# A decoder layer on eight cores: moved weight requests, row transposes and a split final scaling

### Which function is being tuned?

```python
def decoder_layer(x, ...):
    h = rms_norm(x, g_mix)
    z = h @ w_in                                   # 2048 x 10752
    u = glu[..., :1024] * sigmoid(glu[..., 1024:]) # glu = z[..., :2048] + b_glu
    q, k, v = rope(...), rope(...), z[...]         # 3 groups x 4 heads x 128
    gate_conv, gate_attn = sigmoid(z[..., o4:o5]), sigmoid(z[..., o5:])
    conv_out = silu(layer_norm(depthwise_conv31(u))) @ w_pw + b_pw
    attn_out = o_att @ w_o_att                     # dilated window attention, groups mixed
    x = x + (gate_conv * conv_out + gate_attn * attn_out) @ w_out
    hf = rms_norm(x, g_ffn)
    return x + (silu(hf @ w_gate) * (hf @ w_up)) @ w_down
# the layer's output then goes through rms_norm(x, g_final); the last 30 rows of u,
# and the new keys and values, are outputs too
```

### Which lines change?

The `v_pass` of the last group no longer asks for the next weights (the third gate weights); role B asks for them after the first mix weights. Role A does the same with the request that followed its last GLU phase. In role B's GLU the read-back of phase 0 moves to phase 1, and the row transposes move from the middle of a tile to its end, in two banks. The last tile's final scaling is split over two engines into a new tile `y7`, with the weight `gbc` multiplied in earlier. In role A some layer norm work moves by a tile, sample keys are held back three slots and not two, and sample values may be fetched earlier.

```diff
-    def v_pass(g, first, slot, mid=nothing):
+    def v_pass(g, first, slot, mid=nothing, keep=False):
...
-        done(('p', O3 + 512 * g))
+        if not keep:
+            done(('p', O3 + 512 * g))
...
     def rows_out(n):
-        S.op('pe', lambda e: e.transpose(out=PS[6][0:NR, 0:128], in_=u2[n % 2][...], identity=identf))
+        rk = PS[6 + n % 2] if H else PS[6]
+        S.op('pe', lambda e: e.transpose(out=rk[0:NR, 0:128], in_=u2[n % 2][...], identity=identf))
...
                 for ti, n4 in seq:          # glu, ph == 0, role B
                     half(ph, ti, n4)
-                    give_back()
                     mm(ti, n4, 1, 6 + n4)
...
-            done(('glu', ph))
+            if H or ph < 3:
+                done(('glu', ph))
...
-            ks['hold'] = 2 if g else 0
+            ks['hold'] = 3 if g else 0
...
-            while ... and have[bat[vs['load']][0]]:
+            while ... and (have[bat[vs['load']][0]] or (have[0] and bat[vs['load']][1] is not None)):
...
-        def half(ph, ti, n4):               # role B
-            flush()
-
         def slot(ph, ti, n4):
+            if ti == 0 and (n4 == 0 or ph == 3):
+                flush()
+                flush()
...
-        glu(pre, mid, slot, half)
+        glu(pre, mid, slot, nothing)
...
         def slot_q0(j):
-            if j < 2:
+            if j == 1:
+                flush()
                 flush()
...
-            tail = v_pass(g, tail, nothing)
+            tail = v_pass(g, tail, nothing, keep=g == 2)
...
         w2_load(0)                          # role B, after gate(0), tail(), prompt_recip()
         w2_load(1)
+        done(('p', O3 + 1024))
         gate(1)
...
         w2_load(0)                          # role A, after gate(2), conv_all(7)
         w2_load(1)
+        done(('glu', 3))
...
         if not H and it == 0:
+            ln_apply(1, range(3, 6))
+        if not H and it == 1:
             stats_of(2)
-            ln_apply(1, range(3, 5))
-        if not H and it == 1:
-            ln_apply(1, range(5, 8))
+            ln_apply(1, range(6, 8))
...
+    y7 = af(P, 2048, 'y7')
+    def gm(j):
+        S.op('dve', lambda e: e.tensor_tensor(out=col(y7, j), in0=col(xacc[7], j), in1=col(gbc, j), op=ALU.mult))
...
     def piece(j):
         late(7)(j)
         S.op('act', lambda e: e.activation(out=junk[...], in_=xacc[7][...], func=AF.Square, accum_out=...))
+        if j == 0:
+            gm(0)
...
+    gm(1)
     S.op('dve', lambda e: e.tensor_reduce(out=stt[:, 7:8], in_=stt[:, 10:14], axis=AX.X, op=ALU.add))
     r7 = stat(stt[:, 7:8], 7)
-    for j in range(4):
-        x_ = xacc[7][:, 512 * j:512 * j + 512]
-        S.op('dve', lambda e: e.scalar_tensor_tensor(out=x_, in0=x_, scalar=r7, in1=gbc[...], op0=ALU.mult, op1=ALU.mult))
-        S.dma('sp' if j % 2 else 'act', io['y'][896:1024, 512 * j:512 * j + 512], x_)
+    gm(2)
+    for j in (0, 1):
+        S.op('act', lambda e: e.activation(out=col(y7, j), in_=col(y7, j), func=AF.Copy, scale=r7))
+        S.dma('act', col(io['y'][896:1024, :], j), col(y7, j))
+    S.op('dve', lambda e: e.scalar_tensor_tensor(out=col(y7, 3), in0=col(xacc[7], 3), scalar=r7, in1=col(gbc, 3), op0=ALU.mult, op1=ALU.mult))
+    S.dma('sp', col(io['y'][896:1024, :], 3), col(y7, 3))
+    S.op('dve', lambda e: e.tensor_scalar(out=col(y7, 2), in0=col(y7, 2), scalar1=r7, scalar2=None, op0=ALU.mult))
+    S.dma('sp', col(io['y'][896:1024, :], 2), col(y7, 2))
```

More of the change, by code:

```diff
@@ L781, in rows_out @@
         rb_ = rowb[n % 2][0:NR, :]
-        S.op('pe', lambda e: e.transpose(out=PS[6][0:NR, 0:128], in_=u2[n % 2][:, TGG[2][1] - NR:TGG[2][1]], identity=identf))
+        rk = PS[6 + n % 2] if H else PS[6]
+        S.op('pe', lambda e: e.transpose(out=rk[0:NR, 0:128], in_=u2[n % 2][:, TGG[2][1] - NR:TGG[2][1]], identity=identf))
         if not H:
@@ L787, in rows_out @@
             S.op('act', lambda e: e.copy(out=c_[:, :, 0:30], in_=PS[6][:, 128:368].rearrange("p (s r) -> p s r", r=30)))
-        S.op('act', lambda e: e.copy(out=rb_, in_=PS[6][0:NR, 0:128]))
+        S.op('act', lambda e: e.copy(out=rb_, in_=rk[0:NR, 0:128]))
         if H:
@@ L1019, in vfetch @@
         def vfetch():
-            while vs['load'] < len(bat) and vs['load'] <= vs['mm'] + 5 and have[bat[vs['load']][0]]:
+            while vs['load'] < len(bat) and vs['load'] <= vs['mm'] + 5 and (have[bat[vs['load']][0]] or (have[0] and bat[vs['load']][1] is not None)):
                 g, ss, ii = bat[vs['load']]
@@ L1669, in late, with col @@
         return lambda j: put(t - 1) if j == 1 and t else None
+    y7 = af(P, 2048, 'y7')
+    def col(ap, j):
+        return ap[:, 512 * j:512 * j + 512]
+    def gm(j):
+        S.op('dve', lambda e: e.tensor_tensor(out=col(y7, j), in0=col(xacc[7], j), in1=col(gbc, j), op=ALU.mult))
     def piece(j):
@@ L1682, in emit_role @@
                 S.dma('sp', io['ys'].rearrange("i (p j c) -> j i p c", p=2, j=4)[j], v3(xs8[32 * j:32 * j + 32, :], 2))
+    gm(1)
     S.op('dve', lambda e: e.tensor_reduce(out=stt[:, 7:8], in_=stt[:, 10:14], axis=AX.X, op=ALU.add))
     r7 = stat(stt[:, 7:8], 7)
-    for j in range(4):
-        x_ = xacc[7][:, 512 * j:512 * j + 512]
-        S.op('dve', lambda e: e.scalar_tensor_tensor(out=x_, in0=x_, scalar=r7, in1=gbc[:, 512 * j:512 * j + 512], op0=ALU.mult, op1=ALU.mult))
-        S.dma('sp' if j % 2 else 'act', io['y'][896:1024, 512 * j:512 * j + 512], x_)
+    gm(2)
[6 more added lines that the diff above has]
+    S.dma('sp', col(io['y'][896:1024, :], 2), col(y7, 2))
     S.drain('sp')
```

### What did one profiled run look like?

The page is one execution under the profiler, slowest core; times in us unless marked ns, Lnnn a source line. Parts: engine busy times, 40 slices in busy tenths (PEclk is TensorE's granted clock), DMA queues, the critical chain, the costliest instruction groups (busy, mean ns, idle before and its releaser), DMA issues.

```text
span 1973.1 us, 26814 instructions; the slowest of 8 cores (1954.7 to 1973.1 us)
## 1 busy us (share of the span) xinstructions
PE 1914.1 (97%) x10223; PEld 951.2 (48%) x10223; DVE 643.8 (33%) x1032; ACT 400.1 (20%) x641; POOL 128.6 (7%) x135
## 2 busy tenths in 40 slices
PE   4889999999999999999999999999999999999997
PEld 3555545555665344444444444444444444444443
DVE  4334372333321222222243504234152341414026
ACT  4555244122233112211032000000000000000013
POOL 0100000000001010010000000000000000000000
PEclk8989999999999999999999999999999999999999
DMA  8986634433445897566868897775876578664503
GB/s 220 191 213 153 124 51 75 68 65 55 75 75 62 149 116 97 101 109 135 222 80 149 128 150 128 136 114 113 150 128 123 112 128 148 96 109 68 91 17 155
DMA packets 204873, 230.78 MB, mean 117 GB/s; under 512 B 5069, under 2 KB 184253, under 8 KB 199745
## 3 DMA queue, kind: packets, MB, share of 16 engines
q0 software_dynamic: 185904, 127.93, 48.9%
q1 hardware_dynamic: 17010, 56.67, 9.1%
q10 hardware_dynamic: 1824, 44.37, 7.6%
HBM read 339.37 MB, written 61.35 MB: 203 GB/s over the span
## 4 chain that ended last, share of the span: by engine, by line
PE 93%; DMA 4%; DVE 1%; ACT 1%; issue 1%; SPq 0%; POOL 0%; DVEq 0%; POOLq 0%; ACTq 0%
PE ps L202 93%; DMA bb<-w_pw 2%; DMA bW<-w_in 1%; DMA ubd<-bubb 1%; DVE bhb L202 1%; ACT bjunk L202 1%; DMA bxb<-xown 0%; DVE bxacc L202 0%; DVE bdgc L202 0%; ACT bstats L202 0%; SPq L223 0%; POOL bW L223 0%; DVE bu L202 0%; POOLq L236 0%; ACT L202 0%
## 5 line engine op out<-in xcount | busy, mean ns | idle before, releaser
L202 PE MATMUL ps<-bmixT,bHW 128*128 128x512 bf16 x2816 | 609.6, 379 | 0.0
L202 PEld LDWEIGHTS ps<-bmixT,bHW 128*128 128x128 bf16 x2816 | 275.5, 98 | 331.8
L202 PE MATMUL ps<-bhT,bW 128*128 128x512 bf16 (+2 forms) x1792 | 353.4, 358 | 5.3 <-DVE bubb L202 4.8
L202 PE MATMUL ps<-bW,bhT 128*128 128x512 bf16 x1568 | 355.0, 379 | 0.0
L202 PE MATMUL ps<-bHW,baq 128*128 128x512 bf16 x1408 | 305.5, 379 | 0.0
L202 PEld LDWEIGHTS ps<-bhT,bW 128*128 128x128 bf16 x1792 | 178.1, 100 | 171.9 <-issue 14.4
L202 PEld LDWEIGHTS ps<-bW,bhT 128*128 128x128 bf16 x1568 | 178.7, 117 | 138.7 <-issue 1.4
L202 DVE TENSOR_TENSOR bxacc<-ps,bxacc 128x512 f32<-128x512 f32 x320 | 220.3, 691 | 66.9 <-DVE bxacc L202 34.1
L202 DVE TENSOR_TENSOR baq<-ps,bsgb 128x512 bf16<-128x512 f32 x88 | 60.9, 692 | 542.4 <-PE ps L202 542.4
L202 PEld LDWEIGHTS ps<-bHW,baq 128*128 128x128 bf16 x1408 | 137.8, 98 | 166.1
L202 ACT ACTIVATE bsgb<-ps 128x512 f32<-128x512 f32 x88 | 52.7, 599 | 792.6 <-PE ps L202 760.8
(11 more groups left out here) (102 smaller groups left out, 974.9 us busy)
## 6 DMA issues: line engine op xcount, KB each, us to landing
bW<-w_in POOLq DMA_DIRECT2D x42, 1024.0 KB, 15.0
bHW<-w_gate POOLq DMA_DIRECT2D x22, 1024.0 KB, 10.9
bHW<-w_up POOLq DMA_DIRECT2D x22, 1024.0 KB, 17.1
bHW<-w_down POOLq DMA_DIRECT2D x22, 1024.0 KB, 15.0
bU<-ubd SPq DMA_DIRECT2D x32, 258.0 KB, 6.8
bxb<-xhalo SPq DMA_DIRECT2D x8, 1024.0 KB, 10.4
bxb<-xown SPq DMA_DIRECT2D x8, 1024.0 KB, 9.9
bxacc<-xown SPq DMA_DIRECT2D x8, 1024.0 KB, 18.0
```

Source lines behind the costliest of these rows:

```text
L202: self.q[eng].append(lambda e: getattr(e, meth)(*a, **kw).then_inc(s, 1))
```

### What were the times without the change?

| what | value |
|---|---|
| time, median of 3 runs | 1976.17 us (1973.55 to 2167.55) |
| the profiled execution: time, and span of its slowest core | 1975.49 us, 1973.1 us |
| core 1: PE, DVE, ACT, POOL busy | 97%, 33%, 20%, 7% |
| chain that ended last, by engine | PE 93%, DMA 4%, DVE 1%, ACT 1%, issue 1% |
| core 1, granted TensorE clock in 60 to 240, 240 to 620, 620 to 660, 660 to 1000 us | 0.94, 1.00, 0.91, 1.00 |

### What did the forecast say?

Role B ends the kernel and is bound by TensorE, busy 97% of the span, so only short stalls can give time. Terms 4.8 + 4.6 + 4 + 1 + 1.5, about 16 us, take 1976 to 1961 us; range 1955 to 1970.

### Did it help?

The edit saved 0.52% of the run time.

The kernel after takes 1965.61 us (median of 7 runs) against 1975.84 us before: the ratio is 0.9948, 95% interval 0.9937 to 0.996, so 10 us less, with 8 to 12 us in the interval. It lies within 2% and inside the forecast range of 1955 to 1970 us, 5 us above the forecast of 1961. (On the chip of the last two runs of this study cores 4 to 7 held a lower clock in every run, so for those two only cores 0 to 3 are compared.)

The account below looks back on a forecast made before the run.

Parts of the forecast that it names:

- five terms: Savings forecast for role B: 4.8 (ubb wait), 4.6 (mix weights), 4 (row transposes), 1 (final scaling), 1.5 us (clock).
- Role A, whose changes I count as nothing: Even cores: about 17 us of slack at the end, so only what the change does to role B counts.
- The 4.8 us wait on `ubb`: Second conv store, role B: dropping phase 0's early read-back lets it go at once; the matmuls' 4.8 us wait vanishes.
- The mix weights: 4.6 us and 1 to 2 us of clock: Last w_pw transfer, role B: asked for first, it lands before use, saving 4.6 us; the clock may return 1 to 2.
- The row transposes: some 4 us: Role B's waits for the hT copy: moved transposes cut about 1.9 us from each of two long ones, some 4 us.
- The final scaling: about 1 us: End of kernel: splitting over two engines replaces about half of four pieces, the last two taking 1.32 us; about 1 us.
- The way to slower: Third gate weights, behind four mix loads, land late and stall role B some 30 us: 1992 us; slower by over 2%: 0.02.

Follow-up runs that it names:

- the last two runs of this study: Two of role A's loads left out: kernel after with old role A, 1961.9 us; kernel before, 1965.7 us; against 1971.5 us for before (cores 0 to 3).

### Why was the prediction right, and what in it was wrong?

The forecast was 1961 us (1955 to 1970) and the kernel takes 1965.6, 10.2 us less than before in place of the forecast 15 to 16. The miss is about the size of one of its five terms, 4.8 us, that brought nothing.

**The main cause of the gain is that role B's mix stage no longer waits for its mix weights.** That stage, from the first gate matmul to the FFN, went from 381.2 to 374.4 us as the mean of the odd cores, 6.8 of the 9.9 us gained between those profiles. Two things together had made the weights late, and taking away either one takes the wait away:

- Role B's own order. With nothing changed but that role B asks for its mix weights before its next gate weights, the weights `w_pw` landed 7.2 us after their issue in place of 29.8 (medians on core 1), and the stage took 375.2 us. With this one thing taken back out of the full change it took 379.0 us.
- The loads of the neighbouring even core. With nothing of the change made, but role A's gate weights of 2 MB in that stretch left out (and a pair of mix weights that it asks for later), `w_pw` landed in 19.3 us. The stage took 374.1 us on cores 1 and 3 in place of 381.0, without a single wait of TensorE in 600 to 680 us, and the slowest of cores 0 to 3 fell from 1971.5 to 1965.7 us.

Role A's part of the change does not make this gain but keeps it. Other parts of the change bring role B to its gates 2.5 us earlier, and role A, itself 10 us faster, issues its loads some 9 us earlier (607.6 instead of 616.6 us on core 0). With role A's changes undone the stage takes 379.4 us, with waits for the attention output, and the kernel 6 us more than with them; leaving out role A's two loads then brings it back to 375.3 us (cores 1 and 3). What counts is the order in time. In the four profiled kernels that have role B's new order and all loads of role A, each odd core's stage goes by when its even neighbour issues these gate weights (each core counts from its own start):

| neighbour's load, against the first gate matmul | mix stage, us | pairs of cores |
|---|---|---|
| 7.2 to 8.8 us ahead | 374.1 | 3 |
| 3.4 us ahead | 374.3 to 375.1 | 2 |
| 0.3 to 2.1 us ahead | 375.1 to 375.8 | 3 |
| 0.2 to 2.3 us behind | 376.5 to 379.1 | 4 |
| 4.0 to 8.4 us behind | 380.9 to 382.3 | 4 |

With the old order the stage took 378.0 to 384.4 us in all 16 pairs of the four profiled kernels that have it and all loads of role A, wherever the neighbour's load fell.

That both cores' loads share something is what the Trainium skill states too, in "HBM Reference", section "Specifications (TRN2)": the two cores of a pair share the bandwidth of their HBM, and a DMA-bound change should be measured with the pair active. The trace agrees in kind: cores 0 and 1 moved 80 to 190 GB/s each while both loaded (with the new order and the old role A, 629 to 640 us), and core 1 some 190 to 220 GB/s alone (after, 630 to 636 us), though in single slices both reached some 200 at once. The page's share of some 358 GB/s per core is not tested here, since these figures count the 2-byte data that lands while the weights are read as 4-byte numbers. That the limit is the pair's HBM and not another shared part was not isolated.

Point by point:

- *"Role A, whose changes I count as nothing"* is the step that was wrong in kind, though it moved the sum little. Slack of 17 us at the end says that role A's own time doesn't count; it says nothing of when role A loads. Within the full change, role A's changes are worth about 6 us of role B's time. What they do alone was not run.
- *The 4.8 us wait on `ubb`, the conv input on its way to the store, should vanish.* It vanished, and a wait of 4.1 us on the read-back of the same data took its place, because the read-back was put behind a load of `x` that waits for a norm. This part alone made no difference (ratio 0.9997, 0.9986 to 1.0007). With the read-back issued ahead of that load, the wait of 4.1 us was gone. The forecast looked at the store that would go earlier and not at the read that would go later; the term of 4.8 us was worth nothing.
- *The mix weights: 4.6 us and 1 to 2 us of clock.* Right in place and near in size: 6.8 us in the stage. The cause given, two loads of the same core ahead in the queue, was one of two; the other is the neighbour's load, which the forecast did not see. `w_pw` was also not the only transfer that suffered: the small read-back that `oT`, the attention output, needs took 11.2 us on core 1 as a median before and 7.8 after. It goes through another queue than the weights. The Trainium skill says in "DMA: Bandwidth & Descriptors", section "Issuing engines are not separate DMA queues", that transfers of all issuing engines run on the same 16 DMA engines and interleave; no run here tests that by itself, since role B's own weight loads were in flight beside the read-back in each. What the runs show is the neighbour's share: the median on core 1 was 11.7 us where, with the new order and the old role A, the loads of both roles fell together, and 8.1 us in the kernel before with role A's loads left out.
- *The row transposes: some 4 us.* The two long waits on the copy to `hT` in their bank went from 2.8 to 0.9 us each, as forecast. Two other waits of 1.8 to 1.9 us came up in their place, on a sigmoid and on the read-back; but the granted clock in 120 to 200 us rose from 0.96 to 1.00, which the forecast did not count here. This part alone saved 3.6 us (1 to 6), so that the size was right is in part luck: two errors cancel.
- *The final scaling: about 1 us.* From the FFN's start to the end 971.4 us became 970.8: 0.6 us.
- *The way to slower, third gate weights that land late and cost 30 us.* It did not come. They were issued at 626.6 us in place of 618.8 on core 1, and no matmul of the mix stage waited for them.

A gain made earlier isn't kept by itself. With the read-back issued at once, the kernel after reached its gates 6.8 us earlier, and had 5.4 of them taken back in the mix stage: the time was the same within its interval (ratio to before 0.9942 against 0.9948). The likely reason is again role A's load, which came 0.2 to 4.2 us behind role B's first gate matmul on the four pairs; in that kernel it was not tested by leaving the load out.

### What carries over to other kernels?

Where the cores of a chip do different work, a core with slack at the end can still set how long another's transfers take: look at what the neighbour loads in the stretch of a DMA wait, and test it by leaving those loads out. When a request is moved in an ordered queue, look at what it now stands behind, not only at what it no longer holds up. And a time saved early has to be followed to the end, since it shifts the later transfers against the neighbour's.

### What was not expected of the hardware?

A wait cost more than its length, because the granted clock fell with it. In the mix stage of the kernel before, waits for `w_pw` of 3.4, 3.5, 4.6 and 6.5 us on cores 5, 3, 1 and 7 came with a clock of 0.96, 0.91, 0.91 and 0.87 over 640 to 680 us (a mean of the two levels, 1.2 and 2.4 GHz). With the mix order alone changed, waits of 0 to 1.5 us came with 1.00 on all four. On core 1 the stage took 381.5 us with the wait of 4.6 us and 374.1 us with role A's two loads left out and no wait there: 7.4 us less for 4.6 us of wait. The clock is the likely rest; 0.91 over 40 us is, as an estimate, 3.6 us.

Small differences in a wait went with the clock too. After the two waits of 2.8 to 2.9 us in 120 to 200 us the granted clock of that stretch was 0.96 to 0.98 on the four odd cores before; with the transposes moved, alone or in the full change, the waits there were 0.9 to 2.0 us and it was 1.00 on all four. (In two variants of the full change one odd core each still had 0.98.) On core 1 PE then did 26 matmuls more in the same busy time (704 against 678).
